# Giving up TensorE's filler products of the identity with itself at six places of a fused two-block transformer kernel

## The edit

All calls of `keep_awake` go, and the function with them. TensorE waits idle on its next semaphore where the products stood. No other instruction, buffer or wait is changed. There are 85 products: 6 + 8 + 4 + 10 + 10 + 12 around the first two layers (the last two of these back to back), and 12 + 9 + 14 ahead of the query projection.

```diff
@@ -648,11 +648,6 @@
                 pe.sem_inc(pe_passed, 1)
 
-            def keep_awake(n, bank):
-
-                for _ in range(n):
-                    mm(ps[:, bank, 0:P], ident, ident, start=True, stop=True)
-
             def split(g, c):
@@ -762,10 +757,8 @@
             pe.wait_ge(small_ready, 16)
-            keep_awake(6, 7)
             for l in range(LAYERS):
                 transposed(l, 0)
-                keep_awake(4 if l else 8, 2)
                 for i in range(TM_G - 2):
                     rows_group(l * LAYER_G + i, l * TM_N + i, i % 2, layer=None if i else l, rest=None if i else l)
                 root_row(l)
@@ -911,8 +904,6 @@
                 for i in range(WO_G):
                     rows_group(gw + i, l * TM_N + (TM_G + i), i % 2, use=None if i else l, place=PLACE, begun=i == 0,
                                by_token=i == WO_G - 1)
-                keep_awake(10, 7)
-            keep_awake(12, 7)
 
             def gates():
@@ -1231,17 +1222,14 @@
             fold_out(WO_G - 1)
-            keep_awake(12, 4)
             pe.wait_ge(so_done, 1)
             settle()
             mm(ps[:, 1, 0:1], mine("quad"), ssq_own, start=True, stop=True).then_inc(ms_full, 1)
-            keep_awake(9, 4)
             pe.wait_ge(xn_own_done, 1)
             settle()
             for kk in range(4):
                 last = pe.transpose(ps[:, 2, kk * P:(kk + 1) * P], xn_own[:, kk * P:(kk + 1) * P], ident)
             last.then_inc(h_own_full, 1)
-            keep_awake(14, 4)
```

## What the kernel has to compute

```python
def _layer(x, ...):                       # run DEPTH = 2 times
    h = _rms_norm(x, g_pre)
    proj = jnp.einsum('bsd,de->bse', h, w_in)
    ...                                   # three kinds of attention, each gated
    y = jnp.einsum('bse,ed->bsd', jnp.concatenate([o_a, o_b, o_c], axis=-1), w_out)
    return x + _rms_norm(y, g_post)

def peer_ffn(h, w_q, sub_keys, w_u, w_v):
    q = (hf @ w_q).reshape(T, PEER_HEADS, 2, PEER_QUERY_DIM // 2)
    s_half = jnp.einsum('thpd,hpkd->thpk', q, sub_keys).astype(F32)
    ...                                   # two-stage top 16 gives 8 x 16 experts for a token
    a = jnp.einsum('cd,ced->ce', hc, w_u[ec]).astype(F32)
    coef = (gc * jax.nn.gelu(a)).astype(dt)
    return jnp.einsum('ce,ced->cd', coef, w_v[ec])

def second_block(x, c, ...):
    ...
    x = x + gate1 * (jnp.concatenate([o_nsa, o_ret], axis=-1) @ w_out[l])
    h2 = rmsnorm(x, g_norm_ffn[l]) * (1.0 + scale2) + shift2
    x = x + gate2 * peer_ffn(h2, ...)
    return rmsnorm(x, g_norm_final)
```

## Where the time went without the edit

| what | value |
|---|---|
| time, median of 3 runs | 1449.79 us (1448.38 to 1451.45) |
| the profiled execution's own time | 1441.5 us |
| its span on the slowest core, number 4 | 1438.7 us (all cores: 1421.0 to 1438.7) |
| mean granted TensorE clock, core 4 | 0.829 |
| busy: PE, DVE, ACT, POOL | 93%, 62%, 38%, 14% of the span |
| chain that ended last: PE, DMA, DVE | 77%, 13%, 7% |
| HBM | 407.37 MB read, 283 GB/s over the span |

### Profiler output for the unedited kernel

The page is one execution under the profiler, slowest core; times in us unless marked ns, Lnnn a source line. Parts: engine busy times, 40 slices in busy tenths (PEclk is TensorE's granted clock), DMA queues, the critical chain, the costliest instruction groups (busy, mean ns, idle before and its releaser), DMA issues.

```text
span 1438.7 us, 16107 instructions; the slowest of 8 cores (1421.0 to 1438.7 us)
## 1 busy us (share of the span) xinstructions
PE 1341.6 (93%) x6549; PEld 1034.7 (72%) x6549; DVE 899.0 (62%) x1029; ACT 540.1 (38%) x816; POOL 207.7 (14%) x180
## 2 busy tenths in 40 slices
PE   8999999999999999999999999989999998676665
PEld 7888988887888788988888788877877755222111
DVE  4556779769877765678876987754443314643333
ACT  6433564335444433356333544443334312100001
POOL 0000144310002000023431000210000000333220
PEclk9889888889988988888889988889999999655555
DMA  9998978958699489897895789749998899999996
GB/s 282 342 292 254 328 251 275 334 187 263 200 323 324 143 283 299 275 337 235 283 321 159 238 280 331 267 157 295 343 329 280 273 329 346 334 335 340 325 344 232
DMA packets 61752, 408.93 MB, mean 284 GB/s; under 512 B 6480, under 2 KB 10704, under 8 KB 13936
## 3 DMA queue, kind: packets, MB, share of 16 engines
q1 hardware_dynamic: 51200, 332.92, 70.3%
q0 software_dynamic: 10480, 75.00, 15.3%
HBM read 407.37 MB, written 0.26 MB: 283 GB/s over the span
## 4 chain that ended last, share of the span: by engine, by line
PE 77%; DMA 13%; DVE 7%; ACT 1%; issue 1%; SPq 0%; POOL 0%; POOLq 0%; ACTq 0%; DVEq 0%
PE ps L678 33%; PE ps L732 14%; DMA BIG<-in_u_rows,BIG 10%; PE ps L736 7%; PE ps L977 4%; PE ps L947 3%; PE ps L965 3%; PE ps L981 2%; DMA aring<-in_stream 2%; DVE BIG L2647 1%; PE ps L908 1%; ACT BIG L1339 1%; DMA X<-in_x 1%; PE ps L828 1%; PE ps L690 1%
## 5 line engine op out<-in xcount | busy, mean ns | idle before, releaser
L2002 DVE TENSOR_TENSOR wl<-ring,wh 128x2048 fp32r<-128x2048 f32 (+1 forms) x132 | 298.5, 2261 | 194.9 <-ACT wh L1339 194.1
L1339 ACT ACTIVATE wh<-ring 128x2048 fp32r<-128x2048 f32 (+2 forms) x147 | 261.8, 1786 | 319.4 <-PE ps L678 178.8
L678 PE MATMUL ps<-wh,hhl 128*128 128x512 f32 (+1 forms) x1312 | 336.8, 413 | 5.7 <-issue 2.2
L678 PEld LDWEIGHTS ps<-wh,hhl 128*128 128x128 f32 x1312 | 267.5, 209 | 58.0 <-issue 6.2
L732 PE MATMUL ps<-hhl,wh 128*128 128x512 f32 x768 | 208.6, 431 | 0.0
L732 PEld LDWEIGHTS ps<-hhl,wh 128*128 128x128 f32 x768 | 162.4, 217 | 29.9
L678 PE MATMUL ps<-wl,hhl 128*128 128x512 f32 (+1 forms) x656 | 173.4, 411 | 0.0
L1835 POOL TENSOR_TENSOR BIG<-BIG 128x256 f32<-128x256 f32 x48 | 98.9, 2061 | 441.0 <-DVE BIG L2012 441.0
L1339 ACT ACTIVATE BIG<-ps 128x256 f32<-128x256 f32 (+4 forms) x141 | 74.8, 540 | 231.5 <-PE ps L981 78.8
L678 PEld LDWEIGHTS ps<-wl,hhl 128*128 128x128 f32 x656 | 133.7, 208 | 25.3
L2020 DVE SCALAR_TENSOR_TENSOR aring<-aring,BIG 128x2048 f32<-128x2048 f32 x64 | 146.1, 2284 | 0.0
(11 more groups left out here) (294 smaller groups left out, 1294.4 us busy)
## 6 DMA issues: line engine op xcount, KB each, us to landing
ring<-in_stream SPq DMA_DIRECT2D x155, 1024.0 KB, 9.5
aring<-in_ada SPq DMA_DIRECT2D x64, 1024.0 KB, 8.7
BIG<-in_ada SPq DMA_DIRECT2D x32, 1024.0 KB, 8.5
BIG<-in_stream SPq DMA_DIRECT2D x29, 1024.0 KB, 13.7
aring<-in_stream SPq DMA_DIRECT2D x17, 1024.0 KB, 12.4
X<-in_stream SPq DMA_DIRECT2D x8, 1024.0 KB, 9.3
ring<-in_stream SPq DMA_DIRECT2D x8, 640.0 KB, 8.2
ring<-in_stream SPq DMA_DIRECT2D x8, 512.0 KB, 6.7
```

The costliest lines, as they stand in the source:

```text
L678: last = mm(ps[:, 2 * pair + t, 0:cols], lhs[:, k, tok], rhs[:, s % 2, w], start=s == 0 and kk == 0 and j == 0, stop=s == R - 1 and kk == ...
L1339: return nc.scalar.activation(o, i, func, **kw)
L2002: return tt(blocks(wl[:, c % 2, :], cols), blocks(ring[:, c, :], cols), blocks(wh[:, c % 2, :].bitcast(F32), cols), ALU.subtract)
```

## Timing with the edit

New time over old: 1.0025, so close to no change.

| what | before | after |
|---|---|---|
| time, median of 15 runs each | 1450.64 us | 1454.2 us |
| ratio | | 1.0025, 95% interval 1.0016 to 1.0034 |
| the profiled execution's own time | 1441.5 us | 1452.52 us |
| span of the slowest core | 1438.7 us | 1450.9 us (core 5) |
| mean granted TensorE clock of the 8 cores | 0.829 to 0.847 | 0.814 to 0.820 |

The kernel is 0.25% slower: 0.0025 x 1450 is 3.6 us. Three of the 15 runs before (1482.06 to 1502.59 us) and two of those after (1474.46 and 1484.66 us, with a lower clock on one die) were in a slower state, and the ratio is that of the others. The spans of the two profiled executions differ by 12.2 us, more than three times as much.

The account below looks back on a forecast made before the run. TensorE waits for other engines where the change acts, so removal saves nothing and slows work behind holes: 1.3 + 1.3 + 3 + 3 us, together 8.6 us less some slack, gave 1457 us, range 1449 to 1470 us.

Parts of the forecast that it names:

- the first layer's end: End of the first layer: a hole of 2.7 us makes real work behind it run at half speed, costing 1.3 us.
- the start: Kernel start: the slow 2.6 us now fall on real work, which loses half of it, 1.3 us.
- ahead of the queries: Before the query projection: TensorE mostly idle, query stage begins at half speed, DMA hides part; 3 us lost.
- less some slack: An unsized deduction from the 8.6 us sum of the four places, before the forecast of 1457 us.
- The mechanism: Behind each hole TensorE is slower: granted clock falls to about 0.5 and real work runs at about half speed.
- the length of the slow stretch: From the kernel's first fillers: at 275 ns and then 129 ns each, some 2.6 us of work were slow.
- The second layer's end: End of the second layer: a hole of 6.2 us and then broken work, 3 us lost.
- DMA hides a part: Query stage: DMA, 0.99 to 1.00 busy, hides part of the half-speed start, leaving 3 us.
- what is removed lies off the path: All fillers: 170 instructions, some 22 us, of which none is saved because TensorE waits for other engines there.

## Afterwards

### Why the prediction held in direction and was twice too large in size

The forecast was 1457 us, 7.2 us more than the 1449.79 us that the kernel before was known to take. Measured were 1454.2 us for 1450.64 us, a loss of 3.6 us, slower as forecast and inside the stated range of 1449 to 1470 us. The main cause that the runs show is work at half clock behind the idle stretch at the first layer's end: 1.6 us in the profiles of the measured pair and 2.06 us with that place's products alone taken out, on a second chip. The rest of the 3.6 us has no shown cause. The sum behind the forecast was a loss of 1.3 us at the start, 1.3 us at the first layer's end, 3 us at the second and 3 us ahead of the queries, 8.6 us less some slack. On the second chip only the second of these was found as a loss that still stands a hundred us later, and 6 of the 8.6 us stood on terms that were not found; that the total came out within a factor of two is in part luck.

- **The mechanism, a hole lowers the clock and real work then runs at half speed, is right.** A hole is a stretch in which TensorE stands idle. With only the fillers of the first layer's end gone, the granted clock between 438 and 442 us was 0.50 for 1.00, and 8 matmuls took 3.75 us for 2.09 us. The Trainium skill, "TensorE: Matmul & The Clock Gate", section "Part 1: The HAM clock gate", has the array drop to 1.2 GHz when it idles and return to 2.4 GHz when it is kept busy. The trace of the first layer's end agrees, with 0.50 behind the hole (438 to 442 us) and, on another core, 1.00 from 444 to 452 us with TensorE busy throughout.
- **The first layer's end was under-sized: 1.3 us forecast, 2.06 us measured.** That is the largest loss shown. With these 14 products alone gone, the second layer's first `up` product came 134.57 us behind the layer's end, for 132.51 us in three kernels that keep them, and no core of the 8 came within 0.8 us of the slowest of the 24 others. In the profiles of the measured pair the 33rd TensorE instruction behind the end stood at 12.4 to 14.0 us on the eight cores after and at 11.2 us on all eight before, 1.6 us later by medians. From that instruction to the first `up` product TensorE was never idle, on any core of any profile, so nothing hides a slow stretch there. The forecast took the length of the slow stretch from the first fillers of the kernel, 2.6 us of work; the clock was low for longer, for 6.8 us by medians over the cores. It also misread these fillers: 275 ns is the time of one instruction, most of them at full clock. At half clock 8 transposes of the same shape take 1.97 us, 246 ns each, so all 12 filler instructions, at 244 ns each, ran slow: 2.93 us.
- **The second layer's end: 3 us forecast, none found.** The step that failed is the assumption that with the fillers the real work behind them runs at full clock. On all cores they kept it up for the first 8 transposes only (1.09 us, for 1.97 us without). The first 16 matmuls took 5.4 to 5.5 us by medians with the fillers and 5.4 us with them alone taken out, where 3.9 us is what they take at full clock. The hole reaches over more than the fillers cover: behind them TensorE waited another 1.76, 0.90 and 1.41 us on one core. Work up to the first product took 11.7 to 12.2 us for 11.4 to 12.0 us, and at the 161st instruction the difference was -0.2 to 0.4 us.
- **Ahead of the queries: 3 us forecast, none found.** Without these 35 products alone the ratio was 1.0001 (0.9986 to 1.0016). The forecast said that DMA hides a part, and it hides what is left to within about 1 us: after some 10 us TensorE waits for the next 1 MB load either way (at 1133.42 us for 1133.07 us). It also said that what is removed lies off the path. That failed here: the filler blocks stand ahead of the query products in TensorE's program, and the last block ended after the data that it was to bridge was ready. The query products began 5.89 us behind the one-column product (the sum of squares for the norm) with them and 4.2 to 4.7 us without, which gives back 1.2 to 1.7 us.
- **The start: 1.3 us forecast, about 1 us found and not seen to last on the second chip.** Without its fillers the 128th TensorE instruction stood 1 us later, and the 401st where it stood in the other kernels (100.8 us for 100.5 to 101.1 us). Waits of TensorE for ACT's `wh`, 0.4 us for 1.0 to 1.4 us, take up part of the delay; cores of one kernel lie up to 4 us apart there. On the chip of the measured pair TensorE has no such wait, so there the term may stand.

What stays open: the four groups were measured on a chip whose four profiles hold no clock of 0.81, the whole change on another, where it was granted for most of the first two layers. One by one they gave ratios of 0.9994, 1.0006, 0.9993 and 1.0001, which do not add up to 1.0025; their intervals, half-widths of 0.0011, 0.0009, 0.0027 and 0.0015, taken together as the root of the sum of squares 0.0034, would allow it. No one of them shows a loss clear of noise, and the 2.06 us of the first layer's end was not seen to last to the second's (425.7 us from end to end, for 423.9 to 426.1 us).

The two profiles of the measured pair, cut at events that both share, give by medians over the cores: 0.8 us lost at the 128th instruction, 1.6 us behind the first layer's end, 0.9 us behind the second's up to the 161st instruction (with cores that overlap), and 1.3 us gained from the last real matmul ahead of the query fillers to the first gather. As an estimate that is 2.0 us of the 3.6. Between these places, where the code is the same, the profile after lost another 11 us. A rival stands here: that the missing fillers change how long the clock stays at 0.81. Up to the first layer's end the profiled execution after spent 341 us at it and the one before 308 us (medians over the cores, summed from the clock's records). But the one before was 9 us faster than that kernel's median, which would explain most of the 11 us by itself, so the pair can't say whether the missing fillers have a part in it. The Trainium skill, "TensorE: Matmul & The Clock Gate", section "Part 1: The HAM clock gate", tells of a peak-current limiter at 13/16 of the clock when three or more cores of a die run dense matmuls. The 0.81 in the clock records of all eight cores fits that figure; that such a limit is the reason on one chip and absent on the other, no run here shows. A run of the whole change on the second chip would have told, and was not made.

### What to carry to other kernels

In this kernel a filler paid only where three things held: TensorE is the engine others wait for right behind the hole, the fillers reach nearly to the end of the hole, and they end before the data comes. Of the four groups one met all three, the first layer's end, and it is worth 1.6 to 2.1 us up to the next stage. Look at the row behind a filler block: with no wait in front of it the filler may have run too long, and a granted clock of 0.5 behind it says that it did not cover enough. Price each hole by its own stretch, from an event that both traces share, and not by the difference of two profiled spans.

### What the runs showed of the hardware

- The same kernel took 1450.64 us on one chip and 1375.53 us on another, 5.2% less. The mean granted clock was 0.83 to 0.85 in the first one's profiled execution, and 0.907 to 0.916 in the profiled executions of the four kernels on the second, whose clock records hold only the levels 1.0 and 0.5. The difference in time is twenty times the effect of the change.
- On that chip the stretch from the first layer's end to the first `up` product behind it repeated to 0.05 us on 23 of 24 cores (132.51 to 132.55 us), which let a 2.06 us effect be read from single profiles, while the timed ratio, with 12 runs, could not tell it from zero.
- TensorE, filled with 22 products in 5.08 us at the second layer's end and then waiting 1.76, 0.90 and 1.41 us between short pieces of work, went to half clock within 25 us of the layer's end on 20 of 24 cores. At the first layer's end, with its fillers and waits of 0.7 and 1.2 us, none of 24 did.
- With those 22 products taken out, the clock was at 0.50 for 10.2 us of these 25, against 5.1 to 6.8 us with them, and the first product came 0.2 to 0.5 us later by medians.
